# A four-layer hybrid step on eight cores: modulation tiles loaded ahead of use, gating rows once per layer, and GpSimd takes a clamp and a scale and shift

**Profiler page.** The page is one execution under the profiler, slowest core; times in us unless marked ns, Lnnn a source line. Parts: engine busy times, 40 slices in busy tenths (PEclk is TensorE's granted clock), DMA queues, the critical chain, the costliest instruction groups (busy, mean ns, idle before and its releaser), DMA issues.

```text
span 2321.5 us, 26800 instructions; the slowest of 8 cores (2303.1 to 2321.5 us)
## 1 busy us (share of the span) xinstructions
PE 2010.3 (87%) x11320; PEld 973.8 (42%) x11320; DVE 1119.7 (48%) x1727; ACT 839.8 (36%) x1304; POOL 201.4 (9%) x257
## 2 busy tenths in 40 slices
PE   1678867889978989999977978788998898999997
PEld 0334323434444444444433433343443454444445
DVE  1587644362215575432477766436211556643126
ACT  1673653231004453320167456323100345432004
POOL 0003000100000120000011110010000013000000
PEclk9878978999988999999988989899998999999999
DMA  9693345455562125565333425435656311223313
GB/s 201 112 144 51 61 85 86 73 105 99 101 145 73 42 40 105 101 126 102 55 66 63 83 46 91 91 73 106 112 97 152 78 42 26 53 51 55 55 19 110
DMA packets 31895, 195.89 MB, mean 84 GB/s; under 512 B 3584, under 2 KB 6168, under 8 KB 11040
## 3 DMA queue, kind: packets, MB, share of 16 engines
q0 software_dynamic: 23040, 163.85, 39.8%
q1 hardware_dynamic: 8736, 30.34, 3.7%
HBM read 351.65 MB, written 6.34 MB: 154 GB/s over the span
## 4 chain that ended last, share of the span: by engine, by line
PE 70%; DVE 12%; DMA 10%; ACT 5%; issue 2%; POOL 0%; SPq 0%; DVEq 0%; ACTq 0%; POOLq 0%
PE pb L878 69%; DMA RING<-w_ada 6%; DVE XS L1211 4%; ACT BIG L1054 2%; DMA XS<-xin 2%; DVE BIG L1219 1%; DVE BIG L1341 1%; DVE XS L1219 1%; DVE BIG L1211 1%; PE pb L1018 1%; ACT BIG L1057 1%; ACT HB L1054 1%; ACT L1054 1%; DMA WST<-sgu_ws 1%; DVE BIG L1216 1%
## 5 line engine op out<-in xcount | busy, mean ns | idle before, releaser
L878 PE MATMUL pb<-HB,RING 128*128 128x512 bf16 x3648 | 870.6, 398 | 63.2 <-ACT HB L1054 37.8
L878 PE MATMUL pb<-BIG,RING 128*128 128x512 bf16 (+1 forms) x3968 | 868.3, 376 | 9.7 <-ACT BIG L1057 7.6
L878 PEld LDWEIGHTS pb<-HB,RING 128*128 128x128 bf16 x3648 | 366.6, 102 | 534.8 <-issue 85.9
L878 PEld LDWEIGHTS pb<-BIG,RING 128*128 128x128 bf16 x3968 | 384.2, 99 | 434.9 <-issue 17.4
L1219 DVE SCALAR_TENSOR_TENSOR BIG<-pb,BIG 128x512 bf16<-128x512 f32 x384 | 263.9, 690 | 363.6 <-ACT BIG L1054 362.9
L1054 ACT ACTIVATE BIG<-pb 128x512 bf16<-128x512 f32 (+1 forms) x432 | 255.1, 596 | 491.4 <-PE pb L878 478.1
L1219 DVE SCALAR_TENSOR_TENSOR XS<-pb,MOD,XS 128x512 f32<-128x512 f32 (+1 forms) x196 | 144.0, 738 | 566.3 <-PE pb L878 566.3
L1054 ACT ACTIVATE HB<-XS 128x512 bf16<-128x512 f32 (+1 forms) x196 | 121.7, 622 | 727.2 <-DVE XS L1219 727.2
L1211 DVE TENSOR_TENSOR XS<-XS,pb 128x1024 f32<-128x1024 f32 (+1 forms) x200 | 231.6, 1172 | 12.8 <-PE pb L1018 10.0
L878 PE MATMUL pb<-SCB,RING 128*128 128x2 bf16 x1536 | 45.8, 164 | 133.2 <-DMA RING<-w_ada 133.2
L878 PE MATMUL pb<-BIG 128*128 128x512 bf16 (+4 forms) x488 | 118.2, 375 | 38.9 <-ACT BIG L1057 17.1
(11 more groups left out here) (77 smaller groups left out, 941.1 us busy)
## 6 DMA issues: line engine op xcount, KB each, us to landing
RING<-ffn_w POOLq DMA_DIRECT2D x82, 1024.0 KB, 8.4
RING<-w_ada POOLq DMA_DIRECT2D x48, 1024.0 KB, 11.8
RING<-w_in_ab POOLq DMA_DIRECT2D x16, 1024.0 KB, 9.6
RING<-w_out_ab POOLq DMA_DIRECT2D x8, 1024.0 KB, 8.8
BIG<-pd SPq DMA_DIRECT2D x4, 2048.0 KB, 11.7
BIG<-w_out_c SPq DMA_DIRECT2D x4, 2048.0 KB, 7.8
XS<-xin SPq DMA_DIRECT2D x8, 512.0 KB, 45.3
yout<-XS SPq DMA_DIRECT2D x8, 512.0 KB, 2.9
```

The lines of the kernel that those rows point to most:

```text
L878: return q.run(e.matmul(out, lhsT=lhsT, rhs=rhs, start=start, stop=stop, **kw))
```

**Starting point.**

- time, median of 3 runs (lowest to highest): 2327.36 us (2324.22 to 2327.53)
- profiled execution: its own time: 2323.26 us
- profiled execution: span of the slowest core: 2321.5 us (cores 2303.1 to 2321.5)
- TensorE busy: 2010.3 us, 87%
- VectorE busy: 1119.7 us, 48%
- ScalarE busy: 839.8 us, 36%
- GpSimd busy: 201.4 us, 9%
- granted TensorE clock of the cores: 0.929 to 0.934
- chain that ended last: TensorE matmuls: 69% of the span
- the same chain: waits for `w_ada` tiles: 6%
- issue to landing of a 1 MB `w_ada` tile, median: 11.8 us

**Reference program.**

```python
m = jax.nn.silu(cond) @ w_ada[l] + b_ada[l]          # six vectors: shift, scale, gate, twice
# even layer, mixer A, for each direction
log_a = -LRU_C * r * jax.nn.softplus(-lam)            # decay a = exp(log_a), at most 1
u = jnp.sqrt(-jnp.expm1(2.0 * log_a)) * (i * xc)
_, h = lax.associative_scan(_affine_combine, (a, u), axis=1)
# even layer, mixer B
v = layer_norm(jax.nn.gelu(v), g, b)                  # vc: v in chunks of 128 positions
mix = jnp.einsum('gpq,bcqgd->bcpgd', ws, vc) + bs.T[None, None, :, :, None]
# every layer, twice
x = layer_norm(DEEPNORM_ALPHA * x + gate * sublayer(x * (1 + scale) + shift), ln_g, ln_b)
```

**Patch.** Three things are changed. `ada` is split in two, a load and a use: in `w1_stream` the tiles are loaded at the end of two hidden groups and used four matmul groups later, two tiles are loaded and used from one step of the second unit's recurrence to the next, and in the tail of the second MLP matmul (`ffn_second`, before an odd layer) three tiles are loaded two groups ahead of their use. The gating rows are computed once per layer, at the end of the first unit's recurrence, into buffers that both units read, and the load of `ws` moves to the end of the first unit's third recurrence step. In the first unit of even layers the clamp of the decay (`amin`) moves from VectorE to GpSimd, and in the first unit of layer 2 the scale and shift of x (`x`) do so too. The filler of the first unit's recurrence in layer 2 is placed at other yields, and the load of the second unit's v tile is two steps later. The diff, cut to its core:

```diff
@@ -148,21 +149,26 @@
         while (li, b) in unfinished:
             drive(background)
 
-    def trickle(n, only=None):
+    def trickle(n, only=None, pool=False):
 
         for s in [s for s in xq if only is None or unit(s[1]) == only][:n]:
             xq.remove(s)
-            o.step("x", *s)
+            o.step("x", *s, pool)
             xdone.add(s)
 
-    def ada(l, nb):
-        t = o.load("w_ada", l, nb)
+    def ada_load(l):
+        nb = ada_next.get(l, 0)
+        ada_next[l] = nb + 1
+        return l, nb, o.load("w_ada", l, nb)
+
+    def ada_use(l, nb, t):
         o.step("ada", l, nb, t, o.bank("mod0", l, nb))
         o.release(t, "ada", l, nb)
 
     def ada_gen(l):
-        for nb in range(12):
-            ada(l, nb)
+
+        while ada_next.get(l, 0) < 12:
+            ada_use(*ada_load(l))
             yield
 
     def z_step(li, b, n, dcs, bk, pool):
@@ -335,14 +341,10 @@
                 o.step("mx", l, g, b, o.bank("mx.t", l, g, b))
         o.release(tile, "ug", l, 3, LAST[u])
 
-    def rows(l, u):
-        o.step("sgrow", l, u, o.bank("sgrow.rs", l, u), o.bank("sgrow.rt", l, u))
-
     def even_layer(l, tiles, filler):
 
 
         j = l // 2
-        o.step("sgu_in", l, 0)
         if l:
             o.step("gw", l, 0)
         else:
@@ -353,17 +355,17 @@
             if at in ("n", "q"):
                 flush_z()
                 sums(2)
-            if l and (at == "u" or (at == "i" and p in (0, 1))):
+            if l and ((at, p) in (("c", -1), ("i", 0)) or (at == "u" and p < 4)):
                 next(filler, None)
             if not l and at == "u" and p < 4:
                 next(filler, None)
                 next(filler, None)
-            if l and at in ("g", "c") and background:
-                drive(background, 2)
+            if (at, p) == ("n", 4):
+                o.step("sgrow1", l, o.bank("sgrow.rs", l))
+            if (at, p) == ("u", 4):
+                o.step("sgrow2", l, o.bank("sgrow.rt", l))
             if l and at in ("c", "q", "u", "i"):
-                trickle(1, 0)
-            if at == "c" and p == -1:
-                rows(l, 0)
+                trickle(1, 0, True)
             if at == "n" and p == 2:
                 tv = o.load("w_in_ab", j, 3)
                 gv = sgu_v(l, 0, tv)
@@ -374,6 +376,7 @@
                 flush_z()
                 if l:
                     norm_later(2 * l - 1, 2)
+                o.step("sgu_in", l)
                 tu = o.load("w_in_ab", j, 2)
                 wo0 = o.load("w_out_ab", j, 0)
             if p == 4 and at in ("n", "c"):
@@ -405,24 +408,22 @@
                     tga = o.load("w_in_ab", j, 1)
         o.step("gw", l, 1)
 
-        agen = ada_gen(l + 1)
-
         def w1_stream():
             queue = [(0, 0), (1, 0), (0, 1), (1, 1)] + [(fq, b) for fq in range(2, 8) for b in BLOCKS[0]]
-            nxt = []
+            late = None
             for fq, b in queue:
                 for fl in range(4):
                     w1_group(l, fq, b, fl)
                     if fl == 3 and b == 1 and fq < 6:
                         o.release(w1t[fq], "w1", l, fq * 4 + 3, 1)
-                        if fq < 2:
+                        if fq in (2, 4):
+                            late = ada_load(l + 1)
+                        else:
                             w1t[fq + 2] = o.load("ffn_w1", l, fq + 2)
-                        else:
-                            next(agen)
-                            nxt.append(fq + 2)
-                    elif fl == 3 and b == 0 and nxt:
-                        f = nxt.pop(0)
-                        w1t[f] = o.load("ffn_w1", l, f)
+                    elif fl == 3 and b == 0 and late:
+                        ada_use(*late)
+                        late = None
+                        w1t[fq + 1] = o.load("ffn_w1", l, fq + 1)
                     yield
 
         w = w1_stream()
@@ -432,21 +433,24 @@
                 next(w, None)
                 drive(background, 1)
 
-        gv = None
+        gv = got = None
         for at, p in lru(l, 1, txa, tga):
             more({"x": 2, "c": 2, "g": 1, "n": 2, "i": 1, "q": 1, "u": 1}[at] if p < 4 else 1)
             if at == "u":
                 trickle(2, 1)
-            if at == "n" and p == 2:
-                tv = o.load("w_in_ab", j, 3)
-                gv = sgu_v(l, 1, tv)
-        o.step("sgu_in", l, 1)
+            if at == "n" and p > 1:
+                if got:
+                    ada_use(*got)
+                if p < 4:
+                    got = ada_load(l + 1)
+                else:
+                    tv = o.load("w_in_ab", j, 3)
+                    gv = sgu_v(l, 1, tv)
         trickle(len(xq), 1)
         tu = o.load("w_in_ab", j, 2)
         for _ in gv:
             more(1)
         wo0 = o.load("w_out_ab", j, 0)
-        rows(l, 1)
         for _ in sgu_mix(l, 1, tu):
             more(1)
         wo1 = o.load("w_out_ab", j, 1)
...
@@ -580,8 +584,12 @@
                 if to_odd and b == 2 and i < 2:
                     for t in (2 * i, 2 * i + 1):
                         s1(l + 1, t)
-                if to_odd and b < 2:
-                    next(agen, None)
+                if to_odd:
+                    n = 3 * b + i
+                    if n in (2, 4, 6):
+                        ada_use(*late)
+                    if n in (0, 2, 4):
+                        late = ada_load(l + 1)
                 if b and i > 1:
                     trickle(4)
                 if l == 1 and b == 1 and i < 2:
@@ -596,9 +604,6 @@
             return first, second_rest(l, res)
         for dc in range(split, 8):
             o.release(res[dc], "w2", l, dc, 4 if lastl else 2)
-        if to_odd:
-            for _ in agen:
-                pass
         if lastl:
             while background:
                 drive(background)
...
@@ -804,10 +805,16 @@
 
     areas = (
         Area(bigb, bigf, 4, 0, yab=0, gwt=4096, xap=5120, xc=(6160, 7184), xcb=8208, ra=(8720, 9744), ig=(10768, 11792), mu=(12816, 13840),
-             v=4096, vg=6160, u=10768, tmp=(11792, 12304), smv=15376, brow=8720, bst=9232, rs=9744, rt=14864),
+             v=4096, vg=6160, u=10768, tmp=(11792, 12304), smv=15376),
         Area(bigb, bigf, 2, 16384, yab=0, gwt=2048, xap=3072, xc=(3592, 4104), xcb=4616, ra=(4872, 5384), ig=(5896, 6408), mu=(6920, 7432),
-             v=2048, vg=3072, u=5896, tmp=(6408, 6920), smv=7944, brow=5384, bst=6920, rs=6408, rt=7432),
+             v=2048, vg=3072, u=5896, tmp=(6408, 6920), smv=7944),
     )
+
+
+    RT = bigf(16384 + 1536, 512).rearrange("p (g n) -> p g n", g=4)
+    BROW = bigf(16384 + 4872, 512)
+    BST = bigf(16384 + 5896, 512).rearrange("p (g n) -> p g n", g=4)
+    RS = bigf(16384 + 6920, 512).rearrange("p (g n) -> p g n", g=4)
 
     PD1 = [bigb(t * 4096, 4096).rearrange("p (c s n) -> p c s n", c=2, s=8) for t in range(2)]
     Y01 = bigb(8192, 4096).rearrange("p (s g n) -> p s g n", s=8, g=4)
@@ -927,23 +934,24 @@
                     q.wait_ge("h", h_before(l), t // 4, kc)
                     ins = mm(banks[bk[0]][:], HB[:, kc, t * 128:(t + 1) * 128], sv[:, kc, :], kc == 0, kc == KC - 1)
                 ins.then_inc(*q.mark("group_full", "v", l, t))
-            elif k == "sgrow":
-                l, u, b1, b2 = a
-                m = areas[u]
-                q.bank(b1)
+            elif k == "sgrow1":
+                l, bk = a
+                q.bank(bk)
                 q.wait_ge("sgu_ws", l)
                 for g in range(4):
-                    ins = mm(banks[b1[0]][0:1, g * 128:(g + 1) * 128], ONESB[:, 0:1], WST[:, g, :], True, True)
-                ins.then_inc(*q.mark("group_full", "sgrow1", l, u))
-                q.bank(b2)
-                q.wait_ge("sgu_lnb", l, u)
-                q.wait_ge("sgu_bs", l, u)
-                q.wait_ge("sgrow.rs", l, u)
+                    ins = mm(banks[bk[0]][0:1, g * 128:(g + 1) * 128], ONESB[:, 0:1], WST[:, g, :], True, True)
+                ins.then_inc(*q.mark("group_full", "sgrow1", l))
+            elif k == "sgrow2":
+                l, bk = a
+                q.bank(bk)
+                q.wait_ge("sgu_lnb", l)
+                q.wait_ge("sgu_bs", l)
+                q.wait_ge("sgrow.rs", l)
                 for g in range(4):
-                    out = banks[b2[0]][:, g * 128:(g + 1) * 128]
-                    mm(out, m.brow[0:1, g * 128:(g + 1) * 128], m.rs[0:1, g, :], True, False)
-                    ins = mm(out, ONES[0:1, :], m.bst[0:1, g, :], False, True)
-                ins.then_inc(*q.mark("group_full", "sgrow2", l, u))
+                    out = banks[bk[0]][:, g * 128:(g + 1) * 128]
+                    mm(out, BROW[0:1, g * 128:(g + 1) * 128], RS[0:1, g, :], True, False)
+                    ins = mm(out, ONES[0:1, :], BST[0:1, g, :], False, True)
+                ins.then_inc(*q.mark("group_full", "sgrow2", l))
             elif k == "ug":
                 l, g, b, t, bk = a
                 q.bank(bk)
...
@@ -1305,7 +1314,7 @@
```

(69 more changed lines are left out.)

**Forecast.** TensorE was taken as the limit, stopped by modulation steps in even layers' second unit and second-FFN tail. 125 - 18 + 10 + 12 + 6 - 16 = 119 us, 110 taken for overlap: 2217 us, range 2190 to 2256.

**Effect.** Run time went down by 3.6%.

The changed kernel takes 2243.59 us (median of 4 runs, 2237.91 to 2246.77) against 2327.45 us before (2324.22 to 2328.49). The ratio is 0.9639, 95% interval 0.9618 to 0.9661: 84 us, or 3.6%, faster. The forecast of 2217 us overstated the gain by 27 us, and 2243.59 lies inside the forecast range. The profiled execution took 2243.59 us, its slowest core 2242.0 us.

A forecast was written before the change was run, and what follows sets the result against it.

The forecast's parts named there:

- Waits and clock: Even layers' second unit and second-FFN tail: 98 us of w_ada tile waits and about 27 us of slow clock, together 125.
- 18 us that would not come back: Part of the 125 us kept: 12 us of remaining load waits and 6 us of TensorE catching up with the recurrence.
- gating rows computed once: Gating rows once per layer instead of twice, about 5 us of TensorE each: 10 us gained.
- loads with only four matmul groups of lead: w1 stream: two w_ada tiles per layer and the ffn_w1 tiles behind them still make TensorE wait, 12 us.
- TensorE catching up with the recurrence: Second unit: TensorE now catches up with the recurrence and waits for it, 6 us.
- The clamp in GpSimd's queue: Layer 0: w_ada loads wait behind their own step's clamp and TensorE meets them unlanded, 4 us for four steps, 16 lost.
- Start of the first unit: First unit's gates no longer behind the 10.41 us sgu_ws wait: about 8 us in layer 0, 4 in layer 2.
- a freed VectorE: First unit: clamp and x's scale and shift on GpSimd free a little of VectorE, about 6 us gained.
- overlap discount: On the whole sum: because such waits overlap, 110 us taken of 119.
- The rival that ended slower: Loads behind GpSimd's clamp or x steps late, recurrence paces both units: 125 us given back, 20 lost, 2347 us; chance 0.02.

**Why the prediction was right in its direction and 27 us off in size.**

The main cause of the measured 84 us is that modulation tiles are loaded before TensorE needs them in the second unit's recurrence and in the MLP tail of the even layers. With that part alone undone the kernel took 2353.17 us instead of 2243.59, so it carries some 110 us; the rest of the change costs 1.2% of the kernel before (interval 0.97% to 1.43%), some 28 us.

- **Waits and clock, forecast 125 us, less 18 us that would not come back, and 10 us for gating rows computed once: 117 us outside the first units. The total was right, with terms that made up for each other.** The four stretches in question (the second unit and the tail, in layers 0 and 2) became 48.4 + 17.6 + 37.2 + 17.4 = 120.6 us shorter. TensorE's idle time in front of modulation matmuls there fell from 95.6 to 2.3 us, by 93.3 us, where 98 less 18, 80 us, had been forecast. Neither the 12 us of waits allowed for loads with only four matmul groups of lead nor the 6 us for TensorE catching up with the recurrence show: all of TensorE's idle time in the four stretches fell by the same 93.3 us. Its busy time there fell by 27.4 us (9.4 and 7.1 us in layer 0, 4.5 and 6.4 us in layer 2), where 27 us of clock and 10 us of rows had been forecast. The rows that are gone took 3.9 us of the kernel before in layer 0 (391.10 to 395.00 us) and 3.2 us in layer 2 (1507.98 to 1511.17 us), which leaves 20 to 22 us for the clock, an estimate by difference. That 117 came so near to 120.6 us is in part luck.
- **The clamp in GpSimd's queue, forecast to cost 16 us, 4 for each recurrence step of layer 0. This is the step that failed, by its size.** The mechanism was named rightly: a load that used to go out far ahead of its use now waits behind the clamp of its own step. What the forecast left out is that the clamp itself waits for ScalarE's decay (GpSimd idles 16.63 to 26.77 us before it) and that two tiles are issued behind it and land one after the other. So TensorE idled 14.73 + 5.53, 9.60 + 6.58, 18.15 + 4.36 and 13.15 + 5.93 us in the four steps, 78.0 us in all. For 4 us per step the prediction gives no working. With the clamp put back on VectorE the kernel took 2202.88 us, 41 us less; with the clamp left on GpSimd and only the two loads per step placed ahead of it, 2205.02 us, 39 us less. By the ratios to the kernel before (0.9478 and 0.9481 against 0.9639) both are 37 us. So it is the order of the queue, and not the clamp's duration, that costs 37 to 41 us.
- **Start of the first unit, forecast 8 us in layer 0 and 4 in layer 2 for gates that no longer stand behind the gating weights `ws`, and 6 us for a freed VectorE. This was partly right.** With the clamp back on VectorE layer 0's first unit ends 6.1 us earlier than before (176.0 against 182.07). In layer 2 nothing was won: its first unit took 172.45 us against 170.69 before. Two things in the trace bear on it. One is the load of `ws`, which the change moves behind later work of GpSimd: it stands behind an addition that itself waits 10.11 us for VectorE, and TensorE idles 8.74 us for it, where it had no wait for `ws` in layer 2 before; this wait lies on the chain, and the forecast had no term for it. What it costs in time no run isolates. The other is that VectorE was relieved of 0.69 us operations and paid in others: a tap of the convolution, 1.30 us before, took 2.18 us where it met GpSimd's addition for the layer norm, which the clamp had pushed back to that place. The Trainium skill, "SBUF — State Buffer", section "SBUF: two separate sides", has the rule: GpSimd and VectorE contend for one port pair, an exclusive lock held for the whole instruction, and VectorE needs it for operations with two SBUF inputs and in its two-port modes. The trace agrees in this place: a tap that begins 1.1 us before that addition ends takes 0.9 us longer. It does not everywhere: in layer 0 three taps took 3.93 us, as before (3.92 us), though the first began at 78.84 us and a clamp ran until 79.99 us. On balance VectorE's relief seems to have won about 2 us in layer 2: its first unit took 174.7 us with the clamp put back on VectorE and 174.1 us with clamp and scale and shift both put back, against 171.6 to 172.5 us in the three kernels that have them on GpSimd, each in one profiled execution. In the whole time what the scale and shift alone do is not told apart: with them moved back as well the ratio to before was 0.9483, with the clamp alone moved back 0.9478.
- **An overlap discount of 9 us on the sum** had no row behind it and happened to point the right way.
- **The rival that ended slower**, with every load behind GpSimd's element work late and 2347 us, was the right mechanism in two places: the modulation tiles of layer 0's first unit, and `ws` in layer 2's. In the second unit the clamp is VectorE's, and in layer 2's first unit TensorE waited for no tile of the ring.

**What to carry to other kernels.**

An engine that issues loads is a queue: element work put into it delays every load behind it by what that work waits for, here ScalarE's result, and not only by its duration. Before moving an operation to such an engine, follow the list for the loads that come behind it and how soon they are needed, or place them ahead of it; here that alone was worth 37 to 39 us. This holds for every load that a change moves: `ws`, loaded later so as not to stand in front of the gates, landed behind other work of GpSimd and made TensorE idle 8.74 us in layer 2. And a wait for a load is removed by giving it a slot and a place in the list earlier than its use, even by four matmul groups.

**What was not expected of the hardware.**

The clamp, one tensor input of 128x1024 f32 and a minimum with 1.0, takes 0.69 us on VectorE and 3.07 us on GpSimd (mean of 16; two took 5.51 us where VectorE was idle for most of the first). The scale and shift of 128x512, one tensor input as well, takes GpSimd as little as 0.77 us (mean of eight 1.38 us) against 0.54 us on VectorE. So for a minimum GpSimd is about four times slower for the same work, and for a multiply and add 1.4 times at best. The Trainium skill, "GPSIMD Engine Reference", section "Engine selection", puts element-wise work with one input at roughly line rate on GpSimd; the scale and shift at its fastest comes near VectorE's time, the minimum does not, and here the measurement decides.

Some operations of VectorE grow longer where GpSimd runs. The timeline of the kernel after, all engines (start, us, engine, line, work, count), shows it in layer 0's and in layer 2's first unit:

```profile
102.28 6.40 POOL L1513 TENSOR_SCALAR BIG<-BIG 128x1024 f32<-128x1024 f32 x2 [21.20 <-ACT BIG L1062]
103.07 1.01 DVE L1358 COPY ST<-BIG 128x4 f32<-128x4 f32 x2
...
106.98 0.81 DVE L1224 TENSOR_SCALAR BIG<-BIG,PT 128x1024 f32<-128x1024 f32 x1
...
1159.18 5.50 POOL L1513 TENSOR_SCALAR BIG<-BIG 128x1024 f32<-128x1024 f32 x2 [2.44 <-ACT BIG L1062]
...
1162.02 1.48 DVE L1224 TENSOR_SCALAR BIG<-BIG,PT 128x1024 f32<-128x1024 f32 x1
1163.54 5.21 DVE L1227 SCALAR_TENSOR_TENSOR BIG<-BIG,PT 128x1024 f32<-128x1024 f32 x3
1164.66 1.29 POOL L1526 TENSOR_TENSOR HB<-HB,XS 128x512 f32<-128x512 f32 x1
```

Two copies of 128x4 take 1.01 us beside the clamp, 0.29 before; the scale of 128x1024 takes 1.48 us, 0.81 before; and the three taps take 5.21 us, 3.92 before, where the addition at 1164.66 meets the second of them. Not every operation does: at 106.98 the same scale took 0.81 us while the clamps ran until 108.68. What decides it is not shown.
